# Input unit 7 of layer 0 as a split unit, and the first S5 readout one unit later

### What is the reference?

```python
h = x @ p['w_in']                       # 264 tokens (256 + 8), 1024 -> 20 x 128
u_a, q_b, k_b, v_b, q_c, k_c, v_c, g_c = jnp.split(h, ...)
# S5: u_a -> bu -> complex diagonal scan over time -> readout with C -> gelu, glu
_, _, xr, xi = lax.associative_scan(s5_combine, (ar, ai, bu_re, bu_im), axis=1)
y = einsum(xr, c_re) - einsum(xi, c_im) + d * uf
# then attention, retention, w_out, layer norm, ConvFFN, layer norm
```

### Which lines change?

Unit 7 of layer 0 becomes a split unit, with its high part in home D. VectorE makes the low halves of x and the low part of unit 7 between the first S5 preparation and the first scans (the low halves of x stood behind those scans). The first readout, `c0`, moves from behind unit 9 to behind unit 10. ScalarE makes the high part of unit 7 after its work behind unit 4, by the rule `i + EARLY_BY in EARLY[L]`. Homes of units 8 to 19 stay.

```diff
-EARLY = [list(range(8, 20)), list(range(6, 20))]
+EARLY = [list(range(7, 20)), list(range(6, 20))]
...
-EARLY_AT = ["ABCDABCDAEFA", "ABCDABCDABDEFA"]
+EARLY_AT = ["DABCDABCDAEFA", "ABCDABCDABDEFA"]
...
-AT = [{"tb": 4, "b0": 5, "ss": 6, "k0": 6, "sc": 7, "tab": 6, "vbt": 9, "b1": 6, "c0": 9, "logs": 9, "srg": 10,
+AT = [{"tb": 4, "b0": 5, "ss": 6, "k0": 6, "sc": 7, "tab": 6, "vbt": 9, "b1": 6, "c0": 10, "logs": 9, "srg": 10,
...
                 s5_pre(L, 0)
-                s5_scan(L, 0)
                 if L == 0:
                     lower_early(L, 0)
                     lower_early(L, 1)
+                    split_lo_early(L, 7)
+                s5_scan(L, 0)
+                if L == 0:
                     split_lo_early(L, 8)
                     split_lo_early(L, 9)
                     s5_readout_step(0)
```

### Where does the old version spend its time?

How to read it: one execution, slowest core, us unless ns; L and a number is a source line. 1 busy time by engine, 2 the same in 40 slices (tenths; PEclk the granted TensorE clock), 3 DMA queues, 4 the chain that set the end, 5 groups by cost and what they waited for, 6 DMA issues and landing times.

```text
span 657.9 us, 14257 instructions
## 1 busy us (share of the span) xinstructions
PE 649.7 (99%) x5424; PEld 619.4 (94%) x5424; DVE 547.9 (83%) x1161; ACT 431.1 (66%) x724; POOL 122.5 (19%) x160
## 2 busy tenths in 40 slices
PE   9999999999999999999999999999999999999997
PEld 7789989989999999999987998998999999999996
DVE  7899989889998988789678896898999898884753
ACT  7878568777666666645848953976867666654343
POOL 0170030230222221200227020104022222220011
PEclk9999999999999999999999999999999999999999
DMA  8776633666674655563457563475666465556411
GB/s 322 248 279 218 194 106 137 232 151 205 215 248 158 197 190 181 193 200 130 161 170 243 179 215 121 133 253 141 225 203 210 143 202 185 191 180 204 166 43 66
DMA packets 43206, 122.33 MB, mean 186 GB/s; under 512 B 5570, under 2 KB 15202, under 8 KB 42626
## 3 DMA queue, kind: packets, MB, share of 16 engines
q1 hardware_dynamic: 40754, 115.68, 52.9%
q0 software_dynamic: 1088, 4.11, 2.7%
q10 hardware_dynamic: 1296, 1.63, 0.7%
HBM read 115.79 MB, written 5.61 MB: 185 GB/s over the span
## 4 chain that ended last, share of the span: by engine, by line
PE 87%; DVE 10%; ACT 1%; issue 1%; DMA 0%; DVEq 0%; ACTq 0%
PE ps L492 21%; PE ps L493 21%; PE ps L494 21%; PE ps L504 4%; PE ps L505 4%; PE ps L506 4%; PE ps L556 2%; PE ps L485 2%; DVE z L1633 1%; DVE z L1641 1%; DVE w_lo L1729 1%; DVE z L1575 1%; DVE acc L1596 1%; PE ps L879 1%; PE ps L673 1%
## 5 line engine op out<-in xcount | busy, mean ns | idle before, releaser
L1729 DVE TENSOR_TENSOR w_lo<-ring,w_hi 128x1024 fp32r<-128x1024 f32 x144 | 176.5, 1228 | 30.2 <-ACT w_hi L1074 28.6
L492 PE MATMUL ps<-x_hi,w_hi 128*128 128x264 f32 x672 | 191.0, 284 | 1.0 <-DVE x_lo L1679 1.0
L493 PE MATMUL ps<-x_lo,w_hi 128*128 128x264 f32 x672 | 190.4, 283 | 0.0
L494 PE MATMUL ps<-x_hi,w_lo 128*128 128x264 f32 x672 | 190.3, 283 | 0.0
L1074 ACT CAST w_hi<-ring 128x1024 fp32r<-128x1024 f32 x144 | 149.9, 1043 | 58.5 <-PE ps L494 56.6
L492 PEld LDWEIGHTS ps<-x_hi,w_hi 128*128 128x128 f32 x672 | 126.5, 188 | 1.9 <-issue 1.8
L493 PEld LDWEIGHTS ps<-x_lo,w_hi 128*128 128x128 f32 x672 | 126.6, 188 | 0.0
L494 PEld LDWEIGHTS ps<-x_hi,w_lo 128*128 128x128 f32 x672 | 126.0, 187 | 0.0
L492 PE MATMUL ps<-hff_hi,w_hi 128*128 128x264 f32 x352 | 100.2, 285 | 0.0
L494 PE MATMUL ps<-hff_hi,w_lo 128*128 128x264 f32 x352 | 99.9, 284 | 0.0
L493 PE MATMUL ps<-hff_lo,w_hi 128*128 128x264 f32 x352 | 99.7, 283 | 0.0
(11 more groups left out here) (415 smaller groups left out, 1318.9 us busy)
## 6 DMA issues: line engine op xcount, KB each, us to landing
ring<-in_units SPq DMA_DIRECT2D x187, 512.0 KB, 3.6
kv<-in_kpool SPq DMA_DIRECT2D x32, 128.0 KB, 2.4
kv<-in_vpool SPq DMA_DIRECT2D x32, 128.0 KB, 2.7
SR<-in_sret SPq DMA_DIRECT2D x2, 1024.0 KB, 6.1
out_rsample<-SR POOLq DMA_DIRECT2D x2, 1024.0 KB, 5.7
out_kv<-hb ACTq DMA_DIRECT2D x2, 528.0 KB, 5.6
VBC<-v_rows POOLq DMA_DIRECT2D x8, 128.0 KB, 3.7
out_y<-x SPq DMA_DIRECT2D x3, 264.0 KB, 2.1
```

Of the source, the lines that this page charges most:

```text
L492: mm(out, wh, hi, start=start, stop=False)
L493: mm(out, wh, lo, start=False, stop=False)
L494: return mm(out, wl, hi, start=False, stop=stop)
L1729: E.did(tt(w_lo[:, slot], ring[:, ring_slot(L * UNITS + i)], w_hi[:, slot].bitcast(F32), ALU.subtract), "w_lo")
```

### How fast was the old version?

| what | value |
|---|---|
| median of 3 runs | 659.67 us |
| the profiled execution: its time, its span | 659.67 us, 657.9 us |
| TensorE busy | 649.7 us (99%) |
| VectorE busy | 547.9 us (83%) |
| ScalarE busy | 431.1 us (66%) |
| chain that ended last | PE 87%, DVE 10%, ACT 1%, issue 1% |
| granted TensorE clock | 1.00 |
| VectorE's first eight scans, layer 0 | 40.92 to 43.50 us |
| TensorE's first readout, from its first product with the S5 state | 55.05 to 56.23 us |
| TensorE busy from 40 to 60 us of the span | 4.93, 5.00, 4.74, 4.95 of each 5.00 us |
| VectorE busy in the same stretches | 4.97, 4.94, 4.89, 4.76 us |

### What was expected?

TensorE, nearly full and fed by a nearly full VectorE, was taken to bound layer 0's input units. Unit 12's 3.8 to 4.1 us delay, containing the first loss and the 1.0 us gain, gave 663.6 us, range 662.2 to 664.9.

### Did it help?

The edit cost 0.93% of the run time.

The changed kernel took 666.24 us (median of 5 runs, 665.04 to 667.17) beside 660.06 us for the kernel before (5 runs): ratio 1.0093, 95% interval 1.0082 to 1.0104, slower by some 6.2 us. The profiled execution took 665.04 us with a span of 663.2 us. The granted clock averaged 0.997 over three of the five runs and 0.993 over the other two (666.51 and 667.17 us); before it was 1.00.

What follows compares the result with a forecast made beforehand.

Steps and rivals of the forecast that it cites:

- The gain: Layer 0, TensorE: unit 7 takes about 2.8 us split in place of 3.83 us unsplit, 1.0 us off TensorE.
- The first stand: TensorE before unit 7, waiting for low halves: about 2.3 us; ScalarE's extra cast may add 0.3 us.
- the sum: VectorE, scans put behind the low halves: those of x end near 43.4 us and unit 7's near 44.7.
- VectorE's wait for the readout, and through it a late unit 12: VectorE's second S5 preparation waits for the later readout, starting some 4.1 us late; unit 12's low part is as late.
- the size of that late start: TensorE at unit 12: only 0.3 us spare, so it starts 3.8 to 4.1 us late, and unit 13 as well.
- The side judged strongest against it: VectorE hides the readout wait, first stall under 1.0 us: some 659.2 us; faster by over 0.2% given 4%.

Runs made afterwards that it cites:

- the six products: The changed kernel with six products of x, overwritten by unit 7, ahead of unit 7's waits: 665.05 us; with the readout also behind unit 9: 662.14 us.
- the kernel with the later cast and the six products: The changed kernel with ScalarE's cast of unit 7 behind its first S5 evacuation and six products of x ahead of unit 7's waits: 665.59 us.

### Why was the prediction right or wrong?

The main cause: the edits make TensorE stand twice in layer 0's input units, 3.03 us before unit 7 and 2.19 us before unit 12 where it had stood 0.3 us in all, and let its clock fall to half speed for 3.4 us behind a stand. Moving the first readout behind unit 10 costs 3.1 us by itself (with only that edit in the kernel before: 663.05 us against 659.91), and splitting unit 7 with the halves ahead of the scans costs 2.7 us by itself (with the readout put back: 662.65 us). Together they give 5.8 of the 6.2 us measured.

**The gain, forecast as 1.0 us from the split form: too large, 0.7 us at full clock.** The forecast set 3.83 us, which runs to the end of the unsplit unit's last product, against 2.8 us, which stops at a first weight load. Counted alike, from the first product to the next piece, unit 7 took 3.67 us unsplit (42.39 to 46.06) and 3.00 us split, in the run with the cast moved (44.75 to 47.75). In the changed kernel it took 4.54 us, 3.4 us of it at half clock, so the gain was a loss of 0.9 us there.

**The first stand, forecast as 2.3 us or up to 0.3 more: too small, 3.03 us.** The prediction gave ScalarE's extra cast 0.3 us. ScalarE in fact stood 1.34 us for unit 7's weights and then cast for 1.05 us ahead of the S5 evacuation, and VectorE started its preparation 0.87 us later than before (37.64, not 36.77). With the cast moved behind the evacuation, unit 7 started at 44.75 us, where the sum had put it (44.7).

**VectorE's wait for the readout, and through it a late unit 12: right, and shown.** With only the readout moved, VectorE stood 3.71 us for it and TensorE 2.19 us before unit 12; with the readout put back these were 0.67 us and nothing. This is a dependency that crosses engines twice: TensorE may start the readout only behind unit 10, VectorE's preparation needs the readout, and unit 12 needs the low part that VectorE makes behind the preparation. The Trainium skill, in "Perfetto Trace Analysis", section "Optimization Strategy", advises to look for the gaps on the contended engine and to find which instruction releases them. In the changed kernel's trace both stands end on VectorE's low parts, and VectorE's one long wait ends on TensorE's readout.

**The step that failed: the size of that late start, forecast as 3.8 to 4.1 us at unit 12 and measured as 5.75 us.** The forecast made this term its whole cost, with the first stand and the gain inside it. The second preparation began 5.9 us late and not 4.1. From the trace, 0.85 us is the low part of unit 10 ending at 58.05 and not at 57.2 (the late cast, for which the forecast had at most 0.3 us); 0.55 us is TensorE reaching unit 10 later than that, at 58.6, because unit 7 ran at half clock; and 0.45 us is unit 10 with the readout taking 4.65 us and not 4.2. In the run with the later cast, at full clock up to there, unit 12 was 4.6 us late (67.19 against 62.63), 0.5 us above the forecast's upper end; unit 10 with the readout took 4.6 us there too. The profiled execution, the fastest of the five, is 5.4 us over the kernel before; what adds the other 0.8 us of the median is not shown.

**In the same step, no term for TensorE's clock.** The prediction took a stand of TensorE as lost for its own length alone and costed everything behind it at the pace of the kernel before. In these traces four of the eight stands of 2.1 to 3.0 us came with 3.4 us at a granted clock of 0.50, which withholds 1.7 us each time. Behind the first stand at most 0.65 us of that counts while the readout is late, for unit 10 waits anyway. Behind the second it counts: with the cast moved, unit 12 took 4.5 us, and 3.0 us in the changed kernel, where the clock had not fallen there (68.38 to 71.36). That the stand brings the fall about is shown by the six products put into it, which left the clock at 1.00 there; with the readout put back, all eight executions with the six products had an average clock of 0.999 or 1.000, against 0.995 to 0.999 without them. What the fall costs in the median is less well shown: each time that the six products were added, the median fell by 0.4 to 1.2 us and the intervals overlap. The Trainium skill, in "TensorE: Matmul & The Clock Gate", section "What's actually happening", has the clock at one of two levels, set by how busy the array has been; the trace agrees, with 0.50 and 1.00 as the only levels that hold.

The averages of the five runs of the changed kernel leave room for a second fall but don't prove it: three at 0.997 took 665.0 to 666.2 us, the two at 0.993 took 666.5 and 667.2. Such an average also holds the time behind TensorE's last product, where a slow clock costs nothing (0.56 from 659 to 661.2 us in the profile with the readout put back).

**The side judged strongest against it, 659.2 us if the waits were hidden,** did not come about: the first stand did not shrink to under 1.0 us. With the readout back, which hides most of VectorE's wait, it was still 2.52 us, and the two runs with hardly any slow clock (0.999) were 1.2 us slower than the kernel before.

Open: how much the late load and cast cost in the median (moving the cast brought unit 12 forward by 1.2 us and the median by nothing that can be told from zero), and why the kernel with the later cast and the six products took over 665 us at full clock.

### What carries over to other kernels?

When a piece of work on a full engine is moved behind another, ask who waits for it on the other engines and what they feed: here 1.4 us of readout put one unit later held VectorE for 3.7 us and came back as 3.1 us on the whole. A cheaper form that needs inputs from two other engines is only cheaper if those inputs are ready; its first user must be placed where they already are. And a stand of TensorE can cost more than its length: of the eight stands of 2.1 to 3.0 us in these traces four came with a slow stretch that withheld 1.7 us more.

### What was not expected of the hardware?

The clock's fall is not fixed to a place, nor to the length of the stand. Of the eight stands, those of 3.03 and 2.52 us and two of 2.19 us came with it, three of 2.19 us and the one of 2.10 us did not. The changed kernel's profiled run had it behind the stand of 3.03 us and not behind that of 2.19 us; with the cast moved it came behind the one of 2.19 us and not behind the one of 2.10 us; with only the readout moved the stand of 2.19 us had none in the profiled run, though one of its four runs showed a granted clock of 0.996 and took 665.18 us instead of 662.5 to 663.1. With the readout back it fell while TensorE still stood: the granted clock is 0.93 from 44 to 45 us, and unit 7 starts at 45.19. The spread of the runs grew as well, from 1.1 us before (5 runs) to 2.1 us for the changed kernel (5) and 3.9 us with the readout back (10); how much of that is the clock is not shown. The load that unit 7's cast waits for was issued at 31.63 us in the changed kernel's profile and at 30.55 before, though nothing ahead of it had changed: the queue's wait for the page numbers took 1.2 us longer (4.6 against 3.4 us). Before the change nothing on the path took note of that. In three of the four profiles with the early cast the chain now runs through that load, and the preparation behind it starts at 37.42, 37.64 and 38.54 us, against 36.77 before. In the changed kernel's chain it stands so:

```profile
31.63 3.61 DMA ring<-in_units
```

This is a second thing beside the clock that varies from execution to execution; its share in the times is not shown.
